# Encoder trunk on one core: Q/K transposes inside the V projection, seven adaptive-norm chunks in the feed-forward, two as weight-ring units multiplied on TensorE

## The edit

- V projection: the transposes of Q run after four of its eight units and those of K after six, both through banks 0 to 3, where the K transposes used banks 4 to 7 after V was copied. Fewer weight splits stand ahead of attention A on ScalarE and VectorE, and the table for Exp is loaded ahead of the copies of V.
- Feed-forward: seven of the nine late chunks stay on VectorE, in another order (K/V, gate of layer 0, then layer 1), spread as 6 or 5 products over each of ten steps; six are summed in the steps and the seventh after the last. The loops over steps are written out.
- The other two chunks (scale and gate of layer 1's second norm) are loaded as eight units each of the weight ring. TensorE multiplies them, not split, with a column of cond broadcast to 128 as weights: one chunk after the feed-forward, with the sum of the seventh chunk, and one after mixer B's output projection, both ahead of the transposes of a norm's result.
- Mixer B: five splits of the output projection's units move ahead of the query norm's squares.

```diff
 MOD1 = (0, 1, 2, 3, 4, 5)
 MODKV = (7, 8)
 ADA_EARLY = 5
-ADA_LATE = 6 + 2
-ADA_CHUNKS = 6 + ADA_LATE
+LATE_SLOTS = MODKV + (MOD0[5],) + MOD1
+LATE_SHIFT_F, LATE_SCALE_F, LATE_GATE_F = 6, 7, 8
+ADA_SHARED = ADA_EARLY + LATE_SHIFT_F + 1
+FF_PRODUCTS = (6, 6, 6, 6, 6, 6, 5, 5, 5, 5)
+FF_SUMS = {2: 0, 3: 1, 4: 2, 6: 3, 7: 4, 9: 5}
+assert sum(FF_PRODUCTS) == (LATE_SHIFT_F + 1) * KT
 S_SPARE = {"A": 5, "B": 0}
...
 CST_COLS = 512 + N_EXP * N_EXP
+RING_ADA = ((U_KV, LATE_SCALE_F), (U_MOE, LATE_GATE_F))
+def ring(unit):
+    return unit + sum(KT for first, _ in RING_ADA if unit >= first)
+def ring_ada(n):
+    return RING_ADA[n // KT][0] + n
 class Units:
...
         return self.turn * self.per + (self.first + k) if self.per else self.first + k
     def landed(self, k):
-        n = 16 * ((self.first + k) // RAW_SLOTS + 1)
+        n = 16 * (ring(self.first + k) // RAW_SLOTS + 1)
         return self.turn * (16 * self.per // RAW_SLOTS) + n if self.per else n
...
             sp.wait_ge(ada_used, 2 * KT - 1)
+            ada_at = [ring_ada(n) for n in range(len(RING_ADA) * KT)]
+            def slot_read(place):
+                if place in ada_at:
+                    sp.wait_ge(ada_pe, ada_at.index(place) + 1)
+                elif place >= 0:
+                    sp.wait_ge(w_lo, place - sum(at < place for at in ada_at) + 1)
+            def load_ada(g, w, col):
+                for k in range(KT):
+                    place = ring_ada(g * KT + k)
+                    slot_read(place - RAW_SLOTS)
+                    sp.dma_start(WRAW[:, place % RAW_SLOTS, :],
+                                 w.rearrange("(p k) n -> k p n", p=P)[k][:, col:col + D]
+                                 ).then_inc(w_landed[place % RAW_SLOTS], 16)
             def load(u, k, src, first_round=False, dst_shape=None):
-                if not first_round:
+                if u.per:
                     sp.wait_ge(w_lo, u.count(k - RAW_SLOTS) + 1)
+                else:
+                    slot_read(ring(u.first + k) - RAW_SLOTS)
                 dst = WRAW[:, u.raw(k), :]
                 if dst_shape is not None:
                     dst = dst.rearrange(*dst_shape[0], **dst_shape[1])
...
                     ff_load_out(u, 6 * b + FF_IN, it * 2 + b)
             ff_load_out(Units(U_KV - FF_OUT), 0, FF_STEPS - 1)
+            load_ada(0, t["ada_w"][1], 4 * D)
             u = Units(U_KV)
             for k in range(KT // 2):
                 load(u, k, kvw_v[k], dst_shape=(("p (k n) -> p k n",), dict(k=2)))
...
                 for k in range(E_OUT):
                     load(u, k0 + k, eout_v[s * E_OUT + k])
+            load_ada(1, t["ada_w"][1], 5 * D)
             def moe_loads(p):
...
                 base += E_IN
+                sp.wait_ge(ada_pe, len(RING_ADA) * KT)
                 with sp.Fori(0, N_EXP - 1) as e:
                     with sp.Fori(0, E_STEPS - 1) as j:
                         u = Units(base, e * E_STEPS + j, E_UNITS)
...
         @block.gpsimd
         def _(pool):
-            def ada_load(chunk, w, col, first=False, turn=0):
-                for k in range(KT):
+            def ada_load(chunk, w, col, first=False, ks=range(KT)):
+                for k in ks:
                     n = chunk * KT + k
                     if not (first and k < ADA_SLOTS):
-                        pool.wait_ge(ada_used, turn * KT + (n - ADA_SLOTS + 1) if chunk_dynamic(turn)
-                                     else n - ADA_SLOTS + 1)
+                        pool.wait_ge(ada_used, n - ADA_SLOTS + 1)
                     pool.dma_start(ADA[:, k % ADA_SLOTS, :], w.rearrange("(p k) n -> k p n", p=P)[k][:, bass.ds(col, D)]
                                    ).then_inc(ada_landed[k % ADA_SLOTS], 16)
...
                            ).then_inc(modb_landed, 16)
             pool.dma_start(GB, t["kv_norm"].rearrange("(o n) -> o n", o=1).partition_broadcast(P)
                            ).then_inc(gain_landed, 16)
-            with pool.Fori(0, 6) as c:
-                ada_load(ADA_EARLY, t["ada_w"][1], c * D, turn=c)
             for c in range(2):
-                ada_load(ADA_EARLY + 6 + c, t["kv_ada_w"], c * D)
-            ada_load(ADA_CHUNKS - 1, t["ada_w"][0], 5 * D)
-            pool.wait_ge(ada_used, ADA_CHUNKS * KT)
-            pool.dma_start(BIAS, bias_src).then_inc(bias_landed, 16)
+                ada_load(ADA_EARLY + c, t["kv_ada_w"], c * D)
+            ada_load(ADA_EARLY + 2, t["ada_w"][0], 5 * D)
+            for c in range(4):
+                ada_load(ADA_EARLY + 3 + c, t["ada_w"][1], c * D)
             pool.wait_ge(gain_used, 3)
             pool.dma_start(GB, t["norm_attn"][1:2, :].partition_broadcast(P)).then_inc(gain_landed, 16)
+            pool.wait_ge(ada_used, ADA_SHARED * KT)
+            pool.dma_start(BIAS, bias_src).then_inc(bias_landed, 16)
             pool.wait_ge(bias_landed, 32)
             pool.memset(BIAS[0:64, :, 192:256], NEG).then_inc(bias_masked, 1)
             pool.memset(BIAS[0:64, :, 0:64], NEG).then_inc(bias_masked, 1)
...
                 act.wait_ge(mod_sum, halves_before + 2)
                 nc.scalar.activation(MOD[:, slot, :], pair(bank), ACT.Copy).then_inc(mod_ready, 2)
+            def ada_row(g, bank):
+                act.wait_ge(ada_pe, (g + 1) * KT)
+                nc.scalar.activation(MOD[:, LATE_SLOTS[RING_ADA[g][1]], :], pair(bank), ACT.Copy
+                                     ).then_inc(mod_ready, 2)
             def ht_his(use, scale=None):
                 for b in range(4):
                     act.wait_ge(ht_psum, 4 * use + b + 1)
...
             act.wait_ge(w_used, U_QKV + 2 * KT)
             block_squares(lambda i: pair(2 * i), D, 3, 16)
             hi(u, *range(20, 24))
+            transposed(0, lambda n: Q[:, n // 2, (n % 2) * 512:(n % 2) * 512 + 512], 0, range(0, 4), qkt_psum)
+            hi(u, 24, 25)
+            transposed(4, lambda n: K[:, n // 2, (n % 2) * 512:(n % 2) * 512 + 512], 1, range(0, 4), qkt_psum)
+            hi(u, 26, 27)
+            load_table(ACT.Exp)
             act.wait_ge(w_used, U_WO)
             for i in range(TB):
                 nc.scalar.activation(V[:, i, :], pair(4 + 2 * i), ACT.Copy).then_inc(v_copied, 1)
-            hi(u, *range(24, 30))
-            transposed(0, lambda n: Q[:, n // 2, (n % 2) * 512:(n % 2) * 512 + 512], 0, range(0, 4), qkt_psum)
-            transposed(4, lambda n: K[:, n // 2, (n % 2) * 512:(n % 2) * 512 + 512], 1, range(4, 8), qkt_psum)
             attention("A")
             act.wait_ge(attn["A"]["o_ready"], TB * HEADS)
...
             load_table(ACT.Sqrt)
             act.wait_ge(x_new, 4)
             norm_root()
+            mod_rows(LATE_SLOTS[LATE_SHIFT_F], 2, 2 * (ADA_EARLY + LATE_SHIFT_F))
+            ada_row(0, 0)
             ht_his(3)
             act.wait_ge(w_used, U_BQ)
             for i in range(TB):
...
             hi(u, *range(0, 8))
             transposed(0, lambda n: KBT[:, 2 * n:2 * n + 2, :].rearrange("p j k -> p (j k)"), 4,
                        range(0, 2), kbt_psum)
+            hi(u, *range(8, 13))
             act.wait_ge(w_used, U_BO)
             block_squares(lambda i: pair(4 + 2 * i), D, 9, 16)
-            hi(u, *range(8, 14))
             transposed(8, lambda n: Q[:, n // 2, (n % 2) * 512:(n % 2) * 512 + 512], 3, range(0, 4), qkt_psum)
             attention("B")
             ht_his(5)
-            hi(u, *range(14, 20))
+            hi(u, *range(13, 20))
...
             norm_root()
+            ada_row(1, 0)
             ht_his(6)
             hi(u, 20, 21)
             load_table(ACT.Exp)
...
             for k in range(20, 24):
                 lo_and_products(k, 2)
             assert next(rest, None) is None
-            lo(u, *range(24, 30))
+            lo(u, *range(24, 28))
             dve.wait_ge(bias_landed, 16)
...
             ht_los(1, scale=gcol[:, 2:3])
-            lo(u, *range(30, 36))
+            lo(u, *range(28, 36))
             dve.wait_ge(w_used, U_FF)
             dve.wait_ge(mod_ready, 4)
             residual(lambda i: pair(4 + 2 * i), MOD0[2], lambda i: H[:, i, :])
...
             dve.wait_ge(modb_landed, 64)
             first = U_FF + FF_IN
-            def late_products(j, ks):
-                slot = (MOD1 + MODKV + (MOD0[5],))[j] if isinstance(j, int) else j
-                products((j + ADA_EARLY) * KT, MOD[:, bass.ds(slot, 1), :].rearrange("p o n -> p (o n)"), ks)
-            WITH_IN = ((2,), (3, 4), (5,), (6, 7))
+            late = iter([divmod(n, KT) for n in range((LATE_SHIFT_F + 1) * KT)])
+            def late_products(n):
+                for c, k in islice(late, n):
+                    products((ADA_EARLY + c) * KT, MOD[:, LATE_SLOTS[c], :], (k,))
             def f_pair(it):
-                u = Units(first, it, RAW_SLOTS) if not isinstance(it, int) else Units(first + it * RAW_SLOTS)
+                u = Units(first + it * RAW_SLOTS)
                 for b in range(2):
                     for k in range(4):
```

(148 more changed lines are left out.)

## What the kernel has to compute

```python
cond = jax.nn.silu(c)
for l in range(DEPTH):                                     # DEPTH = 2
    mod = cond @ ada_w[l] + ada_b[l]                       # 1024 -> 6 * 1024
    sh_a, sc_a, g_a, sh_f, sc_f, g_f = jnp.split(mod, 6, axis=-1)
    h = modulate(rms_norm(x, norm_attn[l]), sh_a, sc_a)    # h * (1 + scale) + shift
    if l < N_A_LAYERS:
        y = diff_attention(h, ...)                         # layer 0: mixer A
    else:
        y = window_attention(h, ..., k_band, v_band, ...)  # layer 1: mixer B
    x = x + g_a[:, None, :] * y
    h = modulate(rms_norm(x, norm_ffn[l]), sh_f, sc_f)
    y = swiglu(h, ...) if l % 2 == 0 else moe_swiglu(h, ...)   # 8 experts, top 2
    x = x + g_f[:, None, :] * y
    if l == N_A_LAYERS - 1:
        k_band, v_band = shared_window_kv(x, cond, kv_ada_w, kv_ada_b, kv_norm, kv_w, kv_k_norm)
return x
```

## Baseline

| What | Value |
|---|---|
| time, median of three (lowest to highest) | 1642.54 us (1641.18 to 1643.54) |
| profiled execution, its own time | 1644.96 us |
| its span in the trace | 1643.3 us |
| mean granted clock of TensorE | 0.927 |
| TensorE busy (matmul) | 1480.1 us, 90% |
| VectorE busy | 1327.8 us, 81% |
| ScalarE busy | 993.6 us, 60% |
| moved by DMA | 501.37 MB, mean 305 GB/s |

### One profiled run, no edit

One profiled execution on the slowest core, in us unless ns is written; L12 is line 12 of the kernel. 1 busy time (PEld: TensorE's weight loads), 2 busy tenths in 40 slices (PEclk: granted clock), 3 DMA queues, 4 the chain that ended last, 5 costly groups with the idle time before them and its releaser, 6 DMA issues.

```text
span 1643.3 us, 22621 instructions
## 1 busy us (share of the span) xinstructions
PE 1480.1 (90%) x6472; PEld 1190.8 (72%) x6472; DVE 1327.8 (81%) x1459; ACT 993.6 (60%) x1303; POOL 107.0 (7%) x165
## 2 busy tenths in 40 slices
PE   6796778999956895899999999999999999999993
PEld 2584556777745684788888888888888888888883
DVE  5897648888665836589989999998989889899984
ACT  3336523344334742478778787777778687787872
POOL 3111111222010000000000000000000000000001
PEclk9796779999978577899999999999999999999997
DMA  9987047999822222599999999999999999999992
GB/s 343 395 315 277 22 133 281 374 364 371 298 90 103 77 66 76 186 377 373 378 388 369 385 384 365 391 383 367 395 380 369 396 377 370 380 378 372 390 373 92
DMA packets 216975, 501.37 MB, mean 305 GB/s; under 512 B 18449, under 2 KB 43233, under 8 KB 216929
## 3 DMA queue, kind: packets, MB, share of 16 engines
q1 hardware_dynamic: 190066, 416.65, 69.0%
q0 software_dynamic: 22064, 80.27, 13.2%
q10 hardware_dynamic: 4800, 3.90, 0.7%
HBM read 487.13 MB, written 13.63 MB: 305 GB/s over the span
## 4 chain that ended last, share of the span: by engine, by line
PE 76%; DVE 12%; DMA 4%; ACT 3%; issue 3%; ACTq 1%; POOLq 0%; POOL 0%; DVEq 0%
PE PS L1300 73%; DMA SHR<-in_ada_w 3%; DVE MOD L870 3%; PE PS L1622 1%; DVE WLO L858 1%; ACT WHI L538 1%; DVE HT_LO L911 1%; PE PS L1368 1%; DVE sm L948 1%; DVE ss L920 1%; DVE H L900 1%; DVE H L902 1%; ACT W L551 1%; DVE X L982 0%; ACTq L661 0%
## 5 line engine op out<-in xcount | busy, mean ns | idle before, releaser
L858 DVE TENSOR_TENSOR WLO<-WRAW,WHI 128x1024 fp32r<-128x1024 f32 x790 | 916.0, 1222 | 71.5 <-ACT WHI L538 71.3
L538 ACT ACTIVATE WHI<-WRAW 128x1024 fp32r<-128x1024 f32 x790 | 778.0, 1052 | 81.8 <-PE PS L1300 80.1
L1300 PE MATMUL PS<-WHI,HT_HI 128*128 128x512 f32 x1280 | 516.6, 404 | 32.4 <-DVE WLO L858 23.9
L1300 PE MATMUL PS<-WLO,HT_HI 128*128 128x512 f32 x1280 | 507.4, 396 | 0.0
L1300 PE MATMUL PS<-WHI,HT_LO 128*128 128x512 f32 x1280 | 433.3, 395 | 0.0
L1300 PEld LDWEIGHTS PS<-WHI,HT_HI 128*128 128x128 f32 x1280 | 246.0, 192 | 88.9 <-issue 18.6
L1300 PEld LDWEIGHTS PS<-WHI,HT_LO 128*128 128x128 f32 x1280 | 245.2, 192 | 53.5
L1300 PEld LDWEIGHTS PS<-WLO,HT_HI 128*128 128x128 f32 x1280 | 245.8, 192 | 49.0
L1300 PE MATMUL PS<-WHI,AT_HI 128*128 128x512 f32 x536 | 213.4, 398 | 8.7 <-DVE WLO L858 8.6
L1300 PE MATMUL PS<-WHI,AT_LO 128*128 128x512 f32 x536 | 208.8, 390 | 0.0
L1300 PE MATMUL PS<-WLO,AT_HI 128*128 128x512 f32 x536 | 208.7, 389 | 0.0
(11 more groups left out here) (181 smaller groups left out, 886.8 us busy)
## 6 DMA issues: line engine op xcount, KB each, us to landing
WRAW<-in_moe_w_in SPq DMA_DIRECT2D x448, 512.0 KB, 6.3
WRAW<-in_moe_w_out SPq DMA_DIRECT2D x224, 512.0 KB, 5.6
SHR<-in_ada_w POOLq DMA_DIRECT2D x96, 512.0 KB, 6.4
WRAW<-in_ffn_w_in SPq DMA_DIRECT2D x88, 256.0 KB, 5.8
WRAW<-in_a_w_qkv SPq DMA_DIRECT2D x24, 512.0 KB, 10.6
WRAW<-in_ffn_w_out SPq DMA_DIRECT2D x22, 512.0 KB, 6.3
SHR<-in_kv_ada_w POOLq DMA_DIRECT2D x16, 512.0 KB, 6.3
WRAW<-in_a_w_o SPq DMA_DIRECT2D x8, 512.0 KB, 7.0
```

The source lines that it names most:

```text
L538: nc.scalar.activation(WHI[:, u.split(k), :], WRAW[:, u.raw(k), :], ACT.Copy).then_inc(w_hi, 1)
L858: V_.tensor_tensor(WLO[:, u.split(k), :], WRAW[:, u.raw(k), :], f32(WHI[:, u.split(k), :]), ALU.subtract).then_inc(w_lo, 1)
L1300: return nc.tensor.matmul(out, a, b, start=start, stop=stop)
```

## Forecast, written ahead of the run

The prediction took the feed-forward steps to be bound by DMA transfers. Its terms, -26 (feed-forward) + 10 (multiplications) - 4 (clock) - 2 (early transposes) + 0 (mixer B), summed to -22 us: 1620.5 us, range 1608 to 1633.

## Measured

The edit hardly moved the run time (-0.21%).

The changed kernel took 1640.24 us, median of 9 (1636.11 to 1644.57), against 1642.54 us before: ratio 0.9979, 95% interval 0.9969 to 0.9989. In a second series it took 1642.81 us against 1643.46 us, ratio 0.9992 (0.9981 to 1.0002). By the medians it is 0.6 to 2.3 us faster, where 22 us were forecast; the interval of the second series holds no change.

What follows compares the result with a forecast made beforehand.

Steps and rivals of the forecast that it cites:

- A feed-forward step is held by transfers.: Feed-forward: DMA share 1.01 at 366 GB/s sets the step; bytes fall from 7.3 to 6.1 MB, about 16.6 us.
- Ten steps at 17.8 us,: Feed-forward: ten steps, spanning 250.0 to 454.7 us before, take 178 us, so about -26 us.
- The two multiplications, +10 us, and 4 us of it back by the clock.: After the feed-forward and before the router: fp32 matmuls cost +5 us each; without the idle, faster matmuls return 4 us.
- Early transposes, -2 us.: Attention A could start after the V projection, but its bias is masked only at 139.7 us: -2 us.
- Mixer B's splits, 0.: Mixer B: five splits ahead of the squares on ScalarE delay them by what they free behind: 0.
- The strongest way to the other side: 38 fp32 matmuls at half clock, +33 us; feed-forward steps stay 19.5 us, gaining 10; about 1671 us; slower 0.03.

## Review

### Why the prediction was wrong

Forecast was 1620.5 us, 22 us faster; the kernel took 1640.2 us, and 0.6 to 2.3 us were gained. The main cause: the feed-forward became only 12.4 us shorter, not 26. Its steps had not been held by transfers, so with fewer bytes a step that kept its column sum still took 19.1 to 19.8 us, against 19.8 on average before: 18.6 us of TensorE's work, and the place of ScalarE's copy of the sum, which the change left as it was. The waits at both ends of the feed-forward stayed too, and the forecast had left them out. The rest of the change, two multiplications and five splits moved ahead of a norm, cost about as much as that gain.

- **"A feed-forward step is held by transfers."** This was the step that failed. In the window read, the DMA share was 1.01 and two steps took 40 us, and the bytes of a step divided by the rate gave just that time, as they must, since the rate was measured over those steps. A full DMA share does not tell whether the rate could be higher. With nothing changed in the kernel before but the place of ScalarE's copies of the column sums, the same bytes moved at 388 instead of 366 GB/s, the steps with a sum fell from 19.8 to 18.8 us, and the kernel took 1635.8 us instead of 1643.5. The copy waits for TensorE, and the splits of the next weight units stand behind it in ScalarE's order: 56.9 us of such waiting from 260 to 430 us, 2.5 us with the copies moved. A transfer of a row stood on the chain of these steps as well, about 6 us in each, but it was not what set their length.
- **"Ten steps at 17.8 us," set against a span of 204.7 us.** From the end of the first input units to the last output units the changed kernel took 193.1 us (249.05 to 442.11), where 178 were forecast. TensorE's own work was forecast well: ten steps at 16.8 us and six sums at 1.8 us are 178.8 us. Above it lie 4.6 us of the copy's place (1.2 us in each of three steps that took 19.8 us, 0.5 in each of two that took 19.1) and 9.7 us at the two ends: there TensorE stands idle for splits of weight units, 3.4 and 3.0 us, and the 24 matmuls of the first step take 8.3 us instead of 5.7 at the lower clock. The span of before held such waits too (5.2 and 3.0 us idle), so taking 178 from it counted them as gained. What did pay was fewer steps with a sum, six instead of nine, 3 x 3.0 = 9 us; most of the other 3.4 us is two steps at 19.1 us and a start that is 1.6 us shorter. The waits at the ends are read from the traces; no run took them away.
- **The two multiplications, +10 us, and 4 us of it back by the clock.** The price was right: the 20 matmuls after the feed-forward took 17.3 us, as forecast, 0.87 us each. In the stage after the feed-forward the changed kernel lost 6.2 us and before the experts 3.7, and 0.9 came back in the K/V projection: 9.0 in all, 6 forecast. With most of the multiplications cut to 32 columns the kernel was 6 to 8 us faster. The clock gave back less than hoped: the 48 matmuls of the K/V projection took 12.85 us instead of 13.70, not 10.9, and not even that is firm, since they took 12.62 us in a kernel without the multiplications. The Trainium skill, "FP8 and Floating Point Precision", section "TensorE Precision Notes", gives true FP32 as four passes through the array. By that and the 0.2275 us at which matmuls of the rounded type follow each other here, an estimate is 0.91 us; the trace's 0.87 us is 4% below it.
- **Early transposes, -2 us.** The reading held, the size did not: the chain runs through the attention bias' transfer, and VectorE's first addition of attention A came at 140.84 and 141.27 us in the two traces instead of 141.74. That is 0.5 to 0.9 us, and at the feed-forward's start 0.2 us were left of it in the second trace (236.19 against 236.39). The kernel before with the early transposes and mixer B's splits alone was not faster (1645.0 us against 1643.0).
- **Mixer B's splits, 0.** Wrong: +3.6 us. The forecast counted only ScalarE's splits, which delay the squares by what they free behind, about 5 us on either side. It forgot VectorE's five splits, 5.76 us, which the change puts ahead of the norm's first step, while before they stood behind the norm. With the splits put back the way from the key transposes to the first logits fell from 19.2 to 14.6 us.
- **The strongest way to the other side**, half clock in all the fp32 matmuls and steps of 19.5 us: the steps with a sum did stay near that (19.1 to 19.8 us), though the four without one took 16.8, and the matmuls ran at full clock (0.87 us each, granted clock 1.00). The terms given for this rival add up to 1669.5 us, not 1671.

What stays open: two traces of the changed kernel are 8.9 us apart, 4.6 us of it between mixer B's output projection and the experts and 2.7 us in the feed-forward, in short stretches that ran once at the lower clock and once not. What sets it in a single execution was not tried.

### What to carry to other kernels

Before calling a stage bound by transfers because its DMA share is 1, look at what a step keeps once the bytes are gone: here a small copy on the engine that prepares the weights waited for TensorE in the middle of the step, and its move alone gained 7.7 us, more than taking two of nine chunks out of the feed-forward, with all that went with it. A time per step times the number of steps is not the span of a stage: what stands at its ends has to be on both sides of the difference. Work put into an engine's idle time has to end before that idle time does; at 17 us in a gap of 14 it also uncovers what used to hide there. When independent work is moved ahead of a dependent chain, count it on every engine that the chain passes.

### What was not expected of the hardware

- DMA share 1.01 was not the end of it: the same loads went at 366 to 370 GB/s in the kernel before and at 387 to 388 GB/s (share 1.04 to 1.05) when only the consumers ran on more smoothly.
- At the end of the feed-forward, after a wait of about 3 us, 24 matmuls took 5.74 us in the trace of before and 7.33 to 8.48 us in those of the two kernels made from it. At the slower pace they start 0.43 us apart, at the faster 0.23. The Trainium skill, "TensorE: Matmul & The Clock Gate", Part 1, section "Wait — 56ns, not 53.3ns?", gives 426.7 ns from start to start at 512 columns while the array is cold; the trace's 0.43 us agrees. Here is the first trace of the changed kernel at that place, where the mean granted clock from 438 to 445 us was 0.54:

```profile
440.01 0.63 PE L1330 MATMUL PS<-WHI,AT_HI 128*128 128x512 f32 x1
440.44 0.63 PE L1330 MATMUL PS<-WLO,AT_HI 128*128 128x512 f32 x1
```
